# Three norms of x computed inside the end of the preceding stage, and a separate pass for the first 128 tokens

**Profile.** How to read it: one execution, slowest core, us unless ns; L and a number is a source line. 1 busy time by engine, 2 the same in 40 slices (tenths; PEclk the granted TensorE clock), 3 DMA queues, 4 the chain that set the end, 5 groups by cost and what they waited for, 6 DMA issues and landing times. The chain is left out here.

```text
span 3868.2 us, 56834 instructions
## 1 busy us (share of the span) xinstructions
PE 3652.3 (94%) x21205; PEld 3173.2 (82%) x21205; DVE 3177.1 (82%) x6579; ACT 1794.5 (46%) x3023; POOL 1115.5 (29%) x836
## 2 busy tenths in 40 slices
PE   7999899789999999999899999996899999999999
PEld 6866789678999999999754647895789999999998
DVE  3347559879999999999863545499799999999998
ACT  4637422574444444444324645225744444444443
POOL 0000004663333333333100000046633333333332
PEclk9989989799999999999989999897999999999999
DMA  7410120699999999999650001203999999999997
GB/s 282 164 55 1 44 108 2 196 308 425 412 414 406 404 404 407 406 407 403 251 196 22 23 22 44 108 2 101 300 420 412 407 406 406 407 405 405 404 404 295
DMA packets 268274, 1033.77 MB, mean 267 GB/s; under 512 B 147072, under 2 KB 150080, under 8 KB 159936
## 3 DMA queue, kind: packets, MB, share of 16 engines
q0 software_dynamic: 77184, 562.07, 36.2%
q1 hardware_dynamic: 190816, 468.07, 31.9%
HBM read 970.69 MB, written 59.39 MB: 266 GB/s over the span
## 5 line engine op out<-in xcount | busy, mean ns | idle before, releaser
L1837 POOL DMA_INDIRECT gbuf<-in_uv,rows x340 | 514.4, 1513 | 865.4 <-DVE hT L2021 795.6
L2021 DVE SCALAR_TENSOR_TENSOR hT<-gbuf,act,hT 128x1024 f32<-128x1024 f32 x336 | 416.9, 1282 | 6.0
L2006 DVE SCALAR_TENSOR_TENSOR gbuf<-gbuf,ht 128x1024 f32<-128x1024 f32 x340 | 401.9, 1218 | 7.2 <-DMA gbuf<-in_uv,rows 7.2
L1837 POOL DMA_INDIRECT xT<-in_uv,rows x172 | 256.7, 1493 | 475.0 <-DVE hT L2021 394.2
L1610 POOL TENSOR_TENSOR eq<-eq,tabs 128x4096 f16<-128x4096 f16 x8 | 63.5, 7935 | 1031.5 <-DVE eq L1660 942.6
L1853 PE MATMUL ps<-h0h,U0h 128*128 128x384 f32 x1024 | 344.5, 336 | 7.8 <-DVE U0l L1980 7.8
L1853 PE MATMUL ps<-h1h,U1h 128*128 128x384 f32 x1024 | 343.9, 336 | 2.5 <-DVE U1l L1980 2.5
L1853 PE MATMUL ps<-h0h,U0l 128*128 128x384 f32 x1024 | 344.2, 336 | 0.0
L1853 PE MATMUL ps<-h0l,U0h 128*128 128x384 f32 x1024 | 343.8, 336 | 0.0
L1853 PE MATMUL ps<-h1h,U1l 128*128 128x384 f32 x1024 | 343.6, 336 | 0.0
L1853 PE MATMUL ps<-h1l,U1h 128*128 128x384 f32 x1024 | 343.3, 335 | 0.0
(11 more groups left out here) (394 smaller groups left out, 9103.8 us busy)
## 6 DMA issues: line engine op xcount, KB each, us to landing
ring<-in_u SPq DMA_DIRECT2D x128, 1024.0 KB, 12.5
ring<-in_v SPq DMA_DIRECT2D x128, 1024.0 KB, 9.2
ring<-in_wts SPq DMA_DIRECT2D x26, 2048.0 KB, 9.3
gates<-ring SPq DMA_DIRECT2D x32, 1536.0 KB, 7.4
ring<-gates SPq DMA_DIRECT2D x64, 768.0 KB, 15.9
V<-in_ada_mid POOLq DMA_DIRECT2D x16, 1024.0 KB, 5.2
xT<-in_ada_late SPq DMA_DIRECT2D x16, 1024.0 KB, 5.0
abuf_c<-in_ada_late POOLq DMA_DIRECT2D x8, 1024.0 KB, 5.2
```

The costliest lines, as they stand in the source:

```text
L1837: pool.indirect_dma_start(out=slots[m % GSLOTS], out_offset=None, in_=inp[f"uv{l}"], in_offset=bass.IndirectOffsetOnAxis(ap=rows[:, c:c + ...
L2006: v.scalar_tensor_tensor(u, u, 1.0, ht[:, m // P, :], ALU.mult, ALU.mult, accum_out=act4[:, n % 2, m % 2:m % 2 + 1]).then_inc(sem(n_ + "do ...
L2021: v.scalar_tensor_tensor(y, x, w, y, ALU.mult, ALU.add).then_inc(sem(n_ + "acc"), 1)
```

**Old kernel.**

| what | before |
|---|---|
| median of 3 runs | 3873.04 us (3872.77 to 3876.74) |
| the profiled execution, its own time | 3870.35 us |
| its span | 3868.2 us |
| PE busy | 3652.3 us (94%) |
| DVE busy | 3177.1 us (82%) |
| ACT busy | 1794.5 us (46%) |
| POOL busy | 1115.5 us (29%) |
| GpSimd addition, 128x4096 f16 (L1610), mean of one | 7935 ns |
| norm of layer 1 ahead of the choice, first square to the first write of hT | 2441.20 to 2455.80 us |
| norm behind the experts of layer 0, the same | 1931.22 to 1945.81 us |

**Reference program.**

```python
def rms_norm(x, g):
    y = xf * lax.rsqrt(jnp.mean(xf * xf, axis=-1, keepdims=True) + EPS)
    return y * g
def modulate(x, g, shift, scale):
    return rms_norm(x, g) * (1.0 + scale) + shift
...
for l in range(2):                       # l = 0: differential attention, l = 1: latent attention (MLA)
    h = modulate(x, norm1[l], sh1, sc1)
    x = x + g1 * (attention_l(h) @ wo)
    h = modulate(x, norm2[l], sh2, sc2)
    x = x + g2 * peer(h, ...)            # scores, top 16 of 128 x 128 keys, then experts
```

**Change tried.**

`norm` and its three blocks are gone. In the output products of attention (`diff_out`, `out_product`) the squares now go into a tile of their own on ScalarE, each as its chunk of x is final; GpSimd adds them one by one into the first, up to chunk 6; TensorE sums that and chunk 7 over partitions with 10 matmuls in place of 20, and spreads the inverse root. At the end of the experts of layer 0 the same is done, with 5 additions on GpSimd and one on VectorE. There the two weight chunks of the compression are loaded ahead of the block's end, the clearing of the semaphores goes partly into the experts' block (norm0_) and for the rest into the compression's SyncE program. In the choice, hT of the first 128 tokens is formed in a pass of its own ahead of the other 512; the first projection waits for that pass alone, the second for VectorE's end of both passes, the fifth for ScalarE's. The scores of the first block's four chunks are put one quarter of a projection earlier.

```diff
-    def norm(l, half, sq):
...
+    def next_squares(act, xsq, k, x_done):
+
+        act.wait_ge(sem("wo_v"), x_done)
+        act.activation(xsq[:, k, :], xT[:, k, :], ACT.Square).then_inc(sem("norm1_sq"), 1)
...
+    def next_adds(pool, xsq):
+
+        for k in range(1, DC - 1):
+            pool.wait_ge(sem("norm1_sq"), k + 1)
+            if k > 1:
+                pool.wait_ge(sem("norm1_add"), k - 1)
+            pool.tensor_tensor(xsq[:, 0, :], xsq[:, 0, :], xsq[:, k, :], ALU.add).then_inc(sem("norm1_add"), 1)
+
+    def next_sums(pe, xsq, first, x_read):
+
+        pe.wait_ge(sem("wo_v"), x_read)
+        pe.wait_ge(sem("norm1_add"), DC - 2)
+        for tb in range(TB):
+            pe.matmul(ps[:, (first + tb) % 8, 0:1], xsq[:, 0, tb * P:(tb + 1) * P], ones[:, 0:1], start=True, stop=False)
+        pe.wait_ge(sem("norm1_sq"), DC)
+        for tb in range(TB):
+            mm = pe.matmul(ps[:, (first + tb) % 8, 0:1], xsq[:, DC - 1, tb * P:(tb + 1) * P], ones[:, 0:1], start=False, stop=True)
+        mm.then_inc(sem("norm1_mm"), 1)
+        pe.wait_ge(sem("norm1_r"), 1)
+        for tb in range(TB):
+            mm = pe.matmul(bank2(6)[:, tb * P:(tb + 1) * P], small[:, 8 + tb:9 + tb].to_broadcast([P, P]), ident,
+                           start=True, stop=True)
...
                 for nb in range(1, DC):
                     round_w(nb)
+                    if nb >= 2:
+                        next_squares(act, xsq, nb - 2, 3 * (nb - 1))
+                for k in range(DC - 2, DC):
+                    next_squares(act, xsq, k, 3 * (k + 1))
+                next_root(act, 0)
...
                             if n == 0 and q == 0:
-                                pe.wait_ge(sem("norm1_h"), 2 * (dc + 1))
+                                pe.wait_ge(sem("norm1_h"), dc + 1)
+                            if n == 1 and q == 0 and dc == 0:
+                                pe.wait_ge(sem("norm1_v"), 3 * DC)
+                            if n == 4 and q == 0 and dc == 0:
+                                pe.wait_ge(sem("norm1_h"), 3 * DC)
...
-                        if q == 1 and n:
+                        if n and q == (0 if n <= 4 else 1):
                             scores((n - 1) // 4, (n - 1) % 4)
...
-                shifted(act, l, 1)
+                shifted(act, l, 1, 0, FIRST_BLOCK)
+                shifted(act, l, 1, DC, OTHER_BLOCKS)
...
-                normed(v, l, 1)
+                normed(v, l, 1, FIRST_BLOCK)
+                normed(v, l, 1, OTHER_BLOCKS)
...
                 sp.dma_start(xT[:], x_dram).then_inc(sem("x_back"), 16)
+                if l == 0:
+                    sp.wait_ge(sem(n_ + "yt"), DC)
+                    for j in (J_WDKV, J_WDQ):
+                        load_chunk(sp, ring, j, {})
...
+                if l == 0:
+                    for k in range(1, 6):
+                        pool.wait_ge(sem("nx_sq"), k + 1)
...
+                        pool.tensor_tensor(xsq[:, 0, :], xsq[:, 0, :], xsq[:, k, :], ALU.add).then_inc(sem("nx_add"), 1)
...
+                    act.wait_ge(sem(n_ + "ysum"), 2)
+                    for k in range(DC):
+                        act.wait_ge(sem(n_ + "x"), 2 * (k + 1))
+                        act.activation(xsq[:, k, :], xT[:, k, :], ACT.Square).then_inc(sem("nx_sq"), 1)
```

More of the change, by code:

```diff
@@ L32 @@
 SEG = ((0, 0, TS), (1, TS, T))
+FIRST_BLOCK, OTHER_BLOCKS = ((0, 0, TP),), ((0, TP, TS), (1, TS, T))
 EPS = 1e-6
@@ L329, in normed, with shifted @@
-    def normed(v, l, half):
+    def normed(v, l, half, parts=SEG):
         for k in range(DC):
-            for c, a, b in SEG:
+            for c, a, b in parts:
                 v.scalar_tensor_tensor(hT[:, k, a:b], xT[:, k, a:b], mod[:, l, 24 * half + 8 + k, c:c + 1],
                                        bank2(6)[:, a:b], ALU.mult, ALU.mult).then_inc(sem(f"norm{half}_v"), 1)
-    def shifted(act, l, half):
+    def shifted(act, l, half, before=3, parts=SEG):
         for k in range(DC):
-            for c, a, b in SEG:
-                act.wait_ge(sem(f"norm{half}_v"), 4 + 2 * k + c)
+            for i, (c, a, b) in enumerate(parts):
+                act.wait_ge(sem(f"norm{half}_v"), before + 1 + len(parts) * k + i)
@@ L762, in _, with next_root, next_inverse, diff_out @@
                         results(w - 3)
-    def diff_out(ring, O, zall, osum, j0, nxt, rinv, hi, lo, wh, wl):
+    def next_squares(act, xsq, k, x_done):
+        act.wait_ge(sem("wo_v"), x_done)
+        act.activation(xsq[:, k, :], xT[:, k, :], ACT.Square).then_inc(sem("norm1_sq"), 1)
+    def next_root(act, first):
+        act.wait_ge(sem("norm1_mm"), 1)
+        if first == 4:
+            act.activation(small[:, 0:4], ps[:, 4:8, 0], ACT.Sqrt, bias=eps[:], scale=1.0 / D)
+            act.activation(small[:, 4:TB], ps[:, 0:1, 0], ACT.Sqrt, bias=eps[:], scale=1.0 / D).then_inc(sem("norm1_sd"), 1)
+        else:
+            act.activation(small[:, 0:TB], ps[:, 0:TB, 0], ACT.Sqrt, bias=eps[:], scale=1.0 / D).then_inc(sem("norm1_sd"), 1)
+    def next_adds(pool, xsq):
[17 more added lines that the diff above has]
+                           start=True, stop=True)
+        mm.then_inc(sem("norm1_bc"), 1)
+    def next_inverse(v):
+        v.wait_ge(sem("norm1_sd"), 1)
+        v.reciprocal(small[:, 8:8 + TB], small[:, 0:TB]).then_inc(sem("norm1_r"), 1)
+    def diff_out(ring, O, zall, osum, j0, nxt, rinv, hi, lo, wh, wl, xsq):
         n = "wo_"
@@ L810, in _ @@
                     passes(nb, high + low, True, True).then_inc(sem(n + "mm"), 1)
+                next_sums(pe, xsq, 4, 3 * (DC - 1))
+            @block.gpsimd
+            def _(pool):
+                next_adds(pool, xsq)
             @block.scalar
@@ L835, in _ @@
                     round_w(nb)
+                    next_squares(act, xsq, nb - 2, 3 * (nb - 1))
+                for k in range(DC - 2, DC):
+                    next_squares(act, xsq, k, 3 * (k + 1))
+                next_root(act, 4)
             @block.vector
@@ L883, in _, with out_product @@
                         rest_w(nb + 2)
-    def out_product(l, ring, oT, j0, nxt, hi, lo, wh, wl):
+                next_inverse(v)
+    def out_product(l, ring, oT, j0, nxt, hi, lo, wh, wl, xsq):
         n = "wo_"
@@ L910, in _ @@
                     mm.then_inc(sem(n + "mm"), 1)
+                next_sums(pe, xsq, 0, 3 * (DC - 1))
+            @block.gpsimd
+            def _(pool):
+                next_adds(pool, xsq)
             @block.scalar
@@ L952, in _, with mla_compress @@
                         rest_w(nb + 2)
-    def mla_compress(ring, cqT, ckvT, kpeT, kpe_sq, kpe_rot, cq_ms, cos, sin, scr, abuf, acc):
+                next_inverse(v)
+    def mla_compress(ring, indT, cqT, ckvT, kpeT, kpe_sq, kpe_rot, cq_ms, cos, sin, scr, abuf, acc):
         parts = [("kv", nb) for nb in range(3)] + [("q", nb) for nb in range(4)]
@@ L963, in _ @@
                 sp.dma_start(cos[:], inp["cos_mla"]).then_inc(sem("mla_in"), 16)
+                sp.dma_start(indT[:], inp["indT"]).then_inc(sem("mla_in"), 16)
                 sp.dma_start(sin[:], inp["sin_mla"]).then_inc(sem("mla_in"), 16)
@@ L967, in _ @@
                 read = {J_WDKV: (sem("cmp_mm"), 3), J_WDQ: (sem("cmp_mm"), 7)}
+                for name in sorted(sems):
+                    if name.startswith(("at_", "mh_", "ch_", "gm_", "ex_", "norm1_", "wo_")):
+                        sp.sem_clear(sems[name])
                 load_chunk(sp, ring, J_GROUP, read)
@@ L1024, in _ @@
             def _(act):
-                shifted(act, 1, 0)
+                shifted(act, 1, 0, 0)
                 for i, (which, nb) in enumerate(parts):
@@ L1413, in _ @@
                 sp.wait_ge(sem("x_away"), 16 * (l + 1))
-                sp.wait_ge(sem("norm1_h"), 2 * DC)
+                sp.wait_ge(sem("norm1_h"), 3 * DC)
                 def half_in(h):
@@ L1798, in experts @@
         Yd = [x[:, :, :].rearrange("p k n -> p (k n)")[:, 0:D] for x in (rawu, rawv)] + [ring[:, 2, 0:D]]
+        xsq = gbuf[:].rearrange("p k n -> p (k n)")[:, 0:DC * T].rearrange("p (k t) -> p k t", k=DC)
+        xsum_banks = (6, 7, 0, 1, 2)
         def up_bank(k):
@@ L1805, in _ @@
             def _(sp):
+                if l == 0:
+                    for name in sorted(sems):
+                        if name.startswith("norm0_"):
+                            sp.sem_clear(sems[name])
                 for q in range(2):
@@ L1839, in _ @@
                         .then_inc(sem(f"row_in{m % GSLOTS}"), 16)
+                if l == 0:
+                    for k in range(1, 6):
+                        pool.wait_ge(sem("nx_sq"), k + 1)
+                        if k > 1:
+                            pool.wait_ge(sem("nx_add"), k - 1)
+                        pool.tensor_tensor(xsq[:, 0, :], xsq[:, 0, :], xsq[:, k, :], ALU.add).then_inc(sem("nx_add"), 1)
             @block.tensor
@@ L1904, in _ @@
                     mm.then_inc(sem(n_ + "yt"), 1)
+                if l == 0:
```

(35 more changed lines are left out.)

**Outcome.** Change in run time: -1.0%.

The changed kernel takes 3834.14 us (median of 4 runs, 3830.08 to 3834.61) against 3874.11 us (3872.77 to 3876.74) before: ratio 0.9895, 95% interval 0.9883 to 0.9908, so 40 us less, within 36 to 45. The profiled executions took 3830.08 us (span 3827.9) after and 3870.35 us (span 3868.2) before: 40.3 us less.

A forecast was written before the change was run, and what follows sets the result against it. Serial chains with mostly idle engines bound the norms, TensorE's projections the choice's first block, TensorE the compression. Savings of 14.5 us a choice, 29 for two, plus 11 behind the experts, sum to 40: 3833 us, range 3823 to 3844.

The forecast's parts named there:

- Norm ahead of the choice: Between last write of x and first of hT: 14.9 us would shrink to 6.7, saving 8.2 us a choice.
- The forecast's terms of what remains: Norm ahead of the choice: square 0.7 us, five sums 2.2, root and reciprocal 0.7, spreading 2.6, block's change 0.3.
- Norm behind the experts: After layer 0's experts: 21.9 us from last x to first hT, 5.5 of it clearing semaphores; saving 11 us.
- The price of GpSimd's additions: Behind the experts: five GpSimd additions at 1.2 to 1.8 us each, estimated from one of 4096 columns, ending near 1928.
- The forecast's way to a slower kernel: GpSimd's additions slow VectorE, clock stays low through first projections and longer; over 40 us new waits, near 3882 us; chance 0.01.
- The first projection: In the choice: it waits for about 3 us of small pieces, not 7.4; 4.5 us taken, lower clock eating part.
- The rival that the gain came from the clock: From hT to first scores: most of 6.1 us from TensorE's shorter low clock, not the pass; near 3839 us; no chance given.
- The scores a quarter earlier: In the choice: last scores of the first block come a quarter projection earlier, 1.8 us, and VectorE follows.

**Why the prediction was right, and which of its terms were off.**

The prediction gave 3833 us, range 3823 to 3844; 3834.1 us was measured, 40 us less than before. The main cause is that three norms no longer stand alone between two stages: from the last write of x to the first write of hT the traces show 8.9, 11.2 and 9.4 us less, 29.5 in sum. With the norms moved and nothing else of the change in the choice, the kernel took 3843.54 us, 32.8 us under the runs of the kernel before beside it. The separate pass for the first 128 tokens, with the first scores put earlier, brings the other 10: alone in the kernel before, these two took it to 3860.65 us (ratio 0.9964, 0.9950 to 0.9978) and shortened the two choices by 4.4 and 5.5 us in the trace.

- **Norm ahead of the choice: forecast 8.2 us each, measured 8.9 and 9.4.** The mechanism was right. The forecast priced five sums at 2.2 us, from the twenty of the kernel before, which ran at a granted clock of 0.50, the lower level of 1.2 GHz. Now they follow the output product after 1 us of waiting. In layer 1 they ran at 1.00 throughout, the 2.4 GHz level, in 1.28 us; in layer 0 the clock fell under way (0.74 over the five) and they took 1.60. The forecast's terms of what remains also add up to 6.5 us and not to the 6.7 it wrote; 6.0 and 5.5 us were measured. The Trainium skill's page "TensorE: Matmul & The Clock Gate", section "What's actually happening", has the engine's clock at one of two levels by how busy it has been; the trace agrees, at 0.50 or 1.00.
- **Norm behind the experts: forecast 11, measured 11.2.** Both halves were read rightly. The changed kernel with nothing but the clearing of semaphores put back into its own block had VectorE wait 8.34 us ahead of hT in place of 2.89, so 5.5 us are the clearing and its block, in which 83 to 89 instructions of SyncE spread over 5.0 to 5.1 us while all other engines waited; its runs (median 3835.04 us, 3830.13 to 3840.78) are too wide to show this. The rest, 5.7 us, is the norm, its block and the issue of the loads. The weights loaded ahead were there in time: TensorE's first product began 1.94 us after the first hT, as before. That SyncE's clearing would not cost the same in the compression was assumed; from its first hT to the first write of x behind it the traces show 446.3 us with the clearing inside, 447.1 and 444.7 without, so no price is seen beyond 2 us.
- **The price of GpSimd's additions: estimated 1.2 to 1.8 us, measured 1.53 to 1.94.** They were expected to be what the middle norm waits for, and to end 4 us behind the last write of x, as they did (4.04). In fact TensorE waited for VectorE's single addition, which took 1.84 us while GpSimd was adding, where the same shape took 0.82 in the kernel before. The forecast's way to a slower kernel, in which GpSimd slows VectorE and the clock stays low, shows in this 1 us alone: ahead of the choice the clock was back 5.9 and 7.0 us after the first hT, where the kernel before needed 11.0 and 11.2.
- **The first projection: forecast 4.5 us a choice, and that the clock eats part of it.** From the first hT to the end of the first projection the traces show 4.7 and 4.3 us less. The time to which the forecast read the first one and a half projections, 2474.7, is 2474.86 in the row; this changes nothing. The rival that the gain came from the clock, restored by the moved norm, fell: with the norms moved and the pass undone, the first scores came 21.3 us after the first hT in layer 1, later than before (20.0), with the full clock back after 13.9 us in place of 11.2. With the pass and the earlier scores alone it was back after 4.5 us, and the scores came at 12.7.
- **The scores a quarter earlier: forecast 1.8 us a choice, measured none in layer 1 and 0.5 us in layer 0.** This is the step that failed. It read rightly that VectorE works 5 of every 8 us on the first block and waits for TensorE, and took a lead of VectorE there for a lead at the end. With this order alone undone, the kernel took 3833.01 us against 3834.14, and from the first hT to the gates' stage layer 1 took 204.65 us in both. VectorE starts the second block 1.8 us sooner after the first hT and gives 1.3 us back in one wait of 1.33 us for that block's last scores, so that 0.2 us are left at that block's end and nothing at the fifth's. With the second block's scores also earlier (3832.91 us), the wait went and another of 1.50 us, for an exponential behind a TensorE-bound copy on ScalarE, came in its place; again 204.6 us.

So the total was met because errors cancelled: 27.4 us forecast for the norms against 29.5, and 12.6 for the pass with its order against 10.4 in the traces of before and after. That is luck in the total, not in the main term.

How much of the 10.4 us belongs to each layer is uncertain to some 2 us: layer 0 gained 6.1 us in the changed kernel and 4.4 with the pass and its order alone, layer 1 4.3 and 5.5. In layer 1 the 1.2 us between these two are there at the first scores already (12.7 us after hT against 13.9), where the clock came back after 4.5 us and 7.0. No run here shows why the clock comes back at different moments in the same code.

**What to carry to other kernels.**

A short reduction that stands as a stage between two others is best folded into the tail of the first, each piece as its input is final, so that only the last piece, the root and the spreading remain on the path; look in the same gap for bookkeeping such as 5 us of semaphore clearing, which another engine's program can hide. When the first consumer can start on a part of the tokens, form that part first. A lead that only the following one of two engines gains is worth little beyond the next point where it waits for the other again: before counting it, follow both engines to the end of the stage.

**What the runs showed of the hardware that was not expected.**

- The price of one-column sums went with the clock: ten records of a 128x1 float32 product took 1.28 us at a granted clock of 1.00 and 2.26 us at 0.50.
- How the first product is fed goes with the moment at which TensorE's clock returns. With the first 128 tokens in a pass of their own it came back 4.5 to 7.1 us after the first hT, in both layers of five kernels; without that pass 11.0 and 11.2 us after it where the norm was a block of its own, and 13.6 and 13.9 where the norm was moved. Why the moved norm puts it off by 2.6 us is open.
- VectorE and GpSimd were slower where both worked on two operands in SBUF. Behind the experts GpSimd's additions of 128x640 float32 took 1.53 to 1.56 us, also beside VectorE's writes of x, which read one operand from PSUM. VectorE's addition of the same shape began while the fourth of them ran and took 1.84 us where it takes 0.82 alone; it ended 0.68 us after the fourth, and the fifth took 1.94:

```profile
1909.22 1.53 POOL L1893 TENSOR_TENSOR gbuf<-gbuf 128x640 f32<-128x640 f32 x1
1910.90 1.94 POOL L1893 TENSOR_TENSOR gbuf<-gbuf 128x640 f32<-128x640 f32 x1
```

  All five kernels with the norms moved show the same (1.84 to 1.86 us for VectorE's addition, 1.93 to 1.94 for the fifth of GpSimd). In the output product GpSimd's addition took 1.76 us where its first 0.3 us ran beside VectorE's subtraction, and 1.57 beside an idle VectorE:

```profile
2388.02 1.23 DVE L963 TENSOR_TENSOR wol<-ring,woh 128x1024 fp32r<-128x1024 f32 x1
...
2388.92 1.76 POOL L747 TENSOR_TENSOR xsq<-xsq 128x640 f32<-128x640 f32 x1 [5.23 <-ACT xsq L730]
...
2410.04 1.57 POOL L747 TENSOR_TENSOR xsq<-xsq 128x640 f32<-128x640 f32 x1 [5.29 <-ACT xsq L730]
```

  GpSimd's additions lasted 0.40 and 0.20 us longer for 0.53 and 0.33 us side by side with VectorE, so they look as if the later engine waits until the other has ended, but for its own first 0.13 us. VectorE's addition fits this too. No run isolates it. The Trainium skill's "GPSIMD Engine Reference", section "Specifications", has GpSimd share its SBUF interfaces with VectorE and names instructions of VectorE with two SBUF inputs as those that contend, which is what both of these are; the durations agree in direction.
